# Loads at the front of a hybrid Fourier and retention layer: x from the fifth tile on and the rotation's tables issued after head 0's weights, the Fourier constants after head 1's

## The diff under test

The loads u = 4 to 7 waited for slice 4 of w_ada and u = 8 on for head 0's weights; now u = 4 on all wait for head 0's weights. The tables of the rotation (cos, sin) were issued right behind head 0's weights; now GpSimd waits until these have landed. The three Fourier constants (M, CS, w_fourier) were issued next; now they follow head 1's weights, which wait for the norm of load 11. The loads of the constants get semaphores of their own, and each user waits for what it reads.

```diff
@@ sp_program
     for u in range(20):
         g, t = u // 4, u % 4
         if u == 4:
-            q.wait_ge(("wada4",))
-        if u == 8:
             q.wait_ge(("winr0", 0))
         if u >= 12:
             q.wait_ge(("xn0", u - 12))
@@ pool_program
     load_head(0, 0)
-    for out, in_ in ((M.COS, M.cd["c_cos"].rearrange("p (t d) -> p t d", t=NT)),
-                     (M.SIN, M.cd["c_sin"].rearrange("p (t d) -> p t d", t=NT)), (M.Mbf, M.cd["c_M"]),
-                     (M.CSbf, M.cd["c_CS"]), (M.wfbf, M.wf_d.rearrange("g c d -> c g d"))):
-        dma(out=out, in_=in_).then_inc(s.up("const", s.total.get("const", 0), by=16), 16)
+    q.wait_ge(("winr0", 0))
+    dma(out=M.COS, in_=M.cd["c_cos"].rearrange("p (t d) -> p t d", t=NT)).then_inc(s.up("cos", by=16), 16)
+    dma(out=M.SIN, in_=M.cd["c_sin"].rearrange("p (t d) -> p t d", t=NT)).then_inc(s.up("sin", by=16), 16)
 
     q.wait_ge(("xn0", 11))
     load_head(0, 1)
+    dma(out=M.Mbf, in_=M.cd["c_M"]).then_inc(s.up("const_M", by=16), 16)
+    dma(out=M.CSbf, in_=M.cd["c_CS"]).then_inc(s.up("const_CS", by=16), 16)
+    dma(out=M.wfbf, in_=M.wf_d.rearrange("g c d -> c g d")).then_inc(s.up("const_wf", by=16), 16)
@@ pe_program, E of fourier
+            q.wait_ge(("const_M",))
@@ pe_program, AB (head 1, fourth step)
-            q.wait_ge(("const", 64))
+            q.wait_ge(("const_CS",), ("const_wf",))
@@ R (rotation)
-            q.wait_ge(("qkv", b, h, 4 * p + 3), ("const", 64))
+            q.wait_ge(("qkv", b, h, 4 * p + 3), ("cos",), ("sin",))
```

## The computation

```python
def layer(x, c, ctx, c_ctx, ...):             # x (16, 2048, 1024), ctx (16, 256, 1024), f32
    shift, scale, gate = split(silu(c) @ w_ada + b_ada, 3)          # w_ada (1024, 3072)
    h_c = modulate(rms_norm(ctx, g_pre), shift_c, scale_c)
    _, _, qc, kc, vc, _ = split(h_c @ w_in)                         # w_in (1024, 3072)
    ret_c, st_fwd, st_bwd = bidirectional_retention(qc, kc, vc, ..., zero, zero)
    h = modulate(rms_norm(x, g_pre), shift, scale)
    f_in, f_gate, q, k, v, r_gate = split(h @ w_in)
    q, k = axial_rotary(q, row, col) * QK_SCALE, axial_rotary(k, row, col)
    ret, _, _ = bidirectional_retention(q, k, v, ..., st_fwd, st_bwd)   # 4 heads of 128
    mixed = real(fft2(f_in by groups of 128, axes=(sequence, channel)))
    y = concat([(mixed @ w_fourier) * silu(f_gate), gated_retention(ret, r_gate)]) @ w_out
    return x + gate * rms_norm(y, g_post)
```

## Where the time went without the edit

| | us |
|---|---|
| median of 3 runs | 757.28 (756.56 to 759.56) |
| the profiled execution, span of its slowest core (core 7) | 756.6 |
| spans of all cores | 745.9 to 756.6 |
| PE (TensorE) busy | 615.8 (81%) |
| ACT (ScalarE) busy | 407.8 (54%) |
| DVE (VectorE) busy | 406.4 (54%) |
| POOL (GpSimd) busy | 107.9 (14%) |

### One profiled run, no edit

One profiled execution on the slowest core, in us unless ns is written; L12 is line 12 of the kernel. 1 busy time (PEld: TensorE's weight loads), 2 busy tenths in 40 slices (PEclk: granted clock), 3 DMA queues, 4 the chain that ended last, 5 costly groups with the idle time before them and its releaser, 6 DMA issues.

```text
span 756.6 us, 13631 instructions; the slowest of 8 cores (745.9 to 756.6 us)
## 1 busy us (share of the span) xinstructions
PE 615.8 (81%) x4272; PEld 358.9 (47%) x4272; DVE 406.4 (54%) x929; ACT 407.8 (54%) x779; POOL 107.9 (14%) x301
## 2 busy tenths in 40 slices
PE   0327667879979897799888899989898888799994
PEld 0214345645656555445444455646455555354441
DVE  2033655775766662412366666776767633122776
ACT  6036944383473762654677657482847636542332
POOL 4000011322113121000011132212131210000000
PEclk9999978999999999999999999999999999999998
DMA  8999538059986028440199987003000086400784
GB/s 184 180 205 307 88 42 127 1 61 190 168 130 96 2 32 127 125 80 1 57 206 215 187 129 101 2 1 113 1 2 1 1 144 104 88 1 1 226 302 167
DMA packets 30305, 79.35 MB, mean 105 GB/s; under 512 B 2966, under 2 KB 13462, under 8 KB 30108
## 3 DMA queue, kind: packets, MB, share of 16 engines
q1 hardware_dynamic: 14988, 49.62, 26.4%
q0 software_dynamic: 15248, 28.88, 25.7%
HBM read 77.99 MB, written 25.17 MB: 136 GB/s over the span
## 4 chain that ended last, share of the span: by engine, by line
PE 58%; DVE 12%; DMA 11%; issue 9%; ACT 8%; POOL 1%; DVEq 1%; SPq 0%; ACTq 0%; POOLq 0%
PE ps L627 14%; PE ps L697 11%; PE ps L511 7%; PE ps L634 6%; ACT R L865 6%; DMA R<-w_in 6%; DVE R L1065 4%; PE ps L611 4%; DMA R<-R 4%; DVE R L1057 3%; DVE R L1062 2%; PE ps L566 2%; PE ps L654 2%; DMA R<-x 1%; PE ps L644 1%
## 5 line engine op out<-in xcount | busy, mean ns | idle before, releaser
L865 ACT ACTIVATE R<-ps 128x512 bf16<-128x512 f32 (+6 forms) x366 | 217.3, 626 | 289.0 <-PE ps L627 106.0
L627 PE MATMUL ps<-R 128*128 128x384 bf16 x1024 | 194.1, 340 | 18.9 <-DMA R<-w_in 9.8
L627 PEld LDWEIGHTS ps<-R 128*128 128x128 bf16 x1024 | 99.1, 101 | 82.5 <-issue 30.8
L1065 DVE SCALAR_TENSOR_TENSOR R<-R,ps 128x128 f32<-128x128 f32 x240 | 83.2, 347 | 72.5 <-PE ps L654 40.5
L1057 DVE TENSOR_TENSOR R<-R 128x1024 bf16<-128x1024 bf16 (+4 forms) x212 | 111.9, 567 | 17.0 <-ACT R L865 6.3
L697 PE MATMUL ps<-R 128*128 128x512 bf16 x512 | 113.3, 379 | 0.0
L475 POOL CAST R<-R 128x128 bf16<-128x128 f32 x240 | 72.6, 303 | 240.3 <-DVE R L1065 240.2
L865 ACT ACTIVATE R<-R 128x512 bf16<-128x512 bf16 (+7 forms) x164 | 96.1, 624 | 8.6 <-DMA R<-x 4.4
L1057 DVE TENSOR_TENSOR R<-ps,R 128x512 bf16<-128x512 f32 (+2 forms) x82 | 50.6, 634 | 75.6 <-PE ps L540 66.0
L697 PEld LDWEIGHTS ps<-R 128*128 128x128 bf16 x512 | 49.3, 98 | 57.4 <-issue 0.9
L865 ACT ACTIVATE R<-ps,R 128x128 bf16<-128x128 f32 (+1 forms) x138 | 56.4, 516 | 26.1 <-DVE R L1065 24.8
(11 more groups left out here) (70 smaller groups left out, 512.2 us busy)
## 6 DMA issues: line engine op xcount, KB each, us to landing
R<-x SPq DMA_DIRECT2D x48, 512.0 KB, 7.0
out<-R POOLq DMA_DIRECT2D x16, 512.0 KB, 9.0
out<-R SPq DMA_DIRECT2D x16, 512.0 KB, 4.4
R<-w_in POOLq DMA_DIRECT2D x6, 1024.0 KB, 18.7
R<-w_ada POOLq DMA_DIRECT2D x8, 512.0 KB, 24.3
R<-w_out POOLq DMA_DIRECT2D x2, 2048.0 KB, 18.5
R<-R SPq DMA_DIRECT2D x64, 64.0 KB
R<-ctx SPq DMA_DIRECT2D x4, 512.0 KB, 13.7
```

The costliest lines, as they stand in the source:

```text
L627: ins = e.matmul(ps[t % 2][:, 0:384], M.hT[:, ic, t * 128:(t + 1) * 128], W(ic, 1024 + h * 512, 1408 + h * 512), start=ic == 0, stop=ic == 7)
L865: return e.activation(out=out, in_=in_, func=func, **kw)
L1065: return e.scalar_tensor_tensor(out=out, in0=in0, scalar=sc, in1=in1, op0=op0, op1=op1)
```

## Timing with the edit

Run time went up by 0.79%.

| | before | with the change |
|---|---|---|
| median, us (4 runs each) | 757.92 (756.56 to 759.56) | 765.21 (763.77 to 765.43) |
| ratio to before | | 1.0079, 95% interval 1.0059 to 1.0099 |
| profiled execution, spans of the cores, us | 745.9 to 756.6 | 755.6 to 761.4 |
| mean of the eight spans, us | 752.1 | 759.1 |

The change makes the kernel slower by 0.79%, 6.0 us. The busy times hardly move (TensorE 615.8 to 616.1 us, ScalarE 407.8 to 408.0); what grows is a wait. The rows give busy us, mean ns of one, then the idle time before them and what ended it: the group with ScalarE's operations on x and the one of TensorE's projections, first in the page before, then in the page after.

What follows compares the result with a forecast made beforehand. The prediction took the chain of waits for head 0's weights, then x tile 8, as the bound, with transfer engines full. Tile 8's square 1.9 us later, partly absorbed in head 0, gave +1.2 us: 758.5 us, range 753 to 763.

Steps and rivals of the forecast that it cites:

- The weights: Start of head 0: without x tiles 4 to 7 beside them, its weights land at about 45 us instead of 52.4.
- The first projection: Head 0: ScalarE runs in program order, so first-projection evictions wait behind tile 7's square and early weights gain little.
- Tile 7: x loads: started at 45 us instead of 30, 2.0 MB x and 0.77 MB tables at 263 GB/s, landing near 57.
- The 2 us until the first bytes: Start of x tiles 4 to 7 at 45 us: 2 us pass before their first bytes.
- the transfer engines are full and stay so: DMA engines in the loading phase: shares of 0.97 to 1.05 persist, so the change mostly reorders bytes.
- From tile 7 to the eviction of its group: After tile 7 lands: square, root, scale and eight transposes, about 5 us; eviction at 62.3 us instead of 59.06.
- From there to tile 8's square: ScalarE after the eviction of tiles 4 to 7 at 62.3 us: tile 8 squared at about 64.1 instead of 62.25.
- The carry to the end: Rest of head 0 moves with tile 8: 1.9 us later, some absorbed in head 0, leaving +1.2 us.
- a later start of the Fourier constants costs nothing: Fourier constants: first read in head 1, so issuing them later costs nothing.
- The forecast's rival: Tiles 4 to 7 get 329 GB/s despite tables, tile 7 lands at 53 us, kernel about 755.2; no separate chance given.

## Review

### What the prediction had right and what it mis-sized

Forecast were 758.5 us, 753 to 763, most likely within 0.5% of the time before; measured were 765.21 us, above that, and 0.79% slower. The main cause of the 0.79% (6 us): the change releases two loads by one event, the landing of head 0's weights at 45.6 us in the mean of the cores. Tiles 4 to 7 of x, which all of head 0 waits for, and the tables of the rotation, needed only later, then share the DMA engines, and these had first stood partly idle. Tile 8's square, the next point of the chain, moved from 61.1 to 68.4 us in the mean of the cores, and the mean of the cores' spans went from 752.1 to 759.1 us. It is the meeting that costs, as each of three ways to undo it shows: with the x loads put back the kernel took 0.9972 of the time before; with the tables held back further, until tile 7 had landed, 0.9993; with GpSimd's wait for head 0's weights taken out, so that the tables go ahead of x, 1.0012 (0.9984 to 1.0040).

- The weights. It was forecast that without x beside them head 0's weights land at about 45 us instead of 52.4. The first projection started at 45.6 us in the mean of the cores, 52.3 before. Right.
- The first projection. It was forecast that early weights gain little, because ScalarE evicts the first projection only behind the square of tile 7. Right: the first eviction came at 62.4 us in the mean of the cores, 55.1 before, though the projection itself was run 6.7 us earlier.
- Tile 7. This is the step that failed. By the forecast, 2.0 MB of x and 0.77 MB of tables at 263 GB/s put the landing of tile 7 near 57 us. It was squared at 60.9 us in the mean of the cores. The term was mis-sized, since all bytes were given one price, that of a stretch of the kernel before in which 1.22 of 1.31 MB were x. On the slowest core a MB of the tables took 6.9 us of the engines and a MB of x 3.5 us, so the tables cost 5.4 us and not the 2.9 us of their bytes. The reason open to view in the program is that the tables are f32 in memory and bf16 once loaded, and the profile counts the bf16: their 0.79 MB are 1.58 MB read, at about 3.5 us per MB, the price of x. The price stood in the trace before: from 52.5 to 57 us GpSimd's loads had the engines nearly alone and moved 158 GB/s, which gives 5.0 us for 0.79 MB. Besides, 0.50 MB of later loads of x, 1.8 us, were moved before tile 7 was complete and were not in the sum. The 2 us until the first bytes were about right: that core's engines filled at about 47 us.
- That the transfer engines are full and stay so, so that the change mostly reorders bytes, was also wrong. On the slowest core their share was 0.82 from 40 to 45.7 us and 0.41 from 45.7 to 48; before, on the same core, it was 1.08 and 1.15. The tables could have been partly out of the way before x came, and the forecast did not ask for it. With GpSimd's wait taken out 0.43 MB of tables went before 45.7 us, into engines that had finished their part of the weights, and tile 7 was squared 5.6 us earlier on the same core.
- From tile 7 to the eviction of its group 5 us were forecast; the slowest core shows 4.8. From there to tile 8's square 1.8 us were forecast, and 2.7 are the mean. That term is short by under a microsecond.
- The carry to the end. That some of the delay is absorbed in head 0 (1.9 us became 1.2 us in the sum) did hardly hold: 7.3 us at tile 8 became 7.0 us in the mean of the spans and 6.0 us by the ratio. In the other kernels too the time follows tile 8's square: moved by +4.0 us with the x loads alone changed (+0.51%, 3.9 us), by -2.0 us with the x loads put back (-0.28%, 2.1 us), by -0.8 us with the tables behind tile 7 (-0.07%, 0.5 us). It follows less closely by +2.2 us without GpSimd's wait (+0.12%, 0.9 us) and by -4.1 us with tiles 4 to 7 released by slice 7 of w_ada (5.6 us between the means of two times each).
- That a later start of the Fourier constants costs nothing was right, and too little. With the x loads late and the tables right behind head 0's weights, the kernel took 1.0051 (1.0032 to 1.0071) of the time before with the constants behind the tables, and 1.0012 (0.9984 to 1.0040) with them behind head 1's weights: about 3 us, a size that the intervals leave loose. In the 15.7 us from 45.7 us on core 4, GpSimd's loads took 29.2% of the engines in the first of these and 12.7% in the second. The forecast credited nothing for it beside tiles 4 to 7. These two kernels differ in the semaphores of the constants too; in the kernel before, VectorE's first rotation waited 3.0 us for the last of the five constants (core 7, 70.1 us), but the chain that ended last does not pass there.
- The forecast's rival, by which x runs at 329 GB/s despite the tables and the kernel takes 755.2 us, did not come: beside the tables x got 1.01 MB in 8 us. Such a rate came where the two were mostly kept apart: without GpSimd's wait 317 GB/s and four tiles 1.6 to 1.8 us apart.

What stays open: of the 5.6 us that taking out GpSimd's wait gives tile 7, 3.0 us are the tables that went ahead; that the later loads no longer cut in before tile 7 is an inference from bytes, and was not tried by itself. Nor was a table load without the conversion to bf16, so that the conversion, and not GpSimd's queue as such, sets the price per MB is an inference from the equal price per number.

### What to carry to other kernels

A wait that orders a load "by need" has two effects: what it takes out of the way of the earlier load, and whom it meets when it is released. Two waits for one event start a race, and the urgent load pays for the other. A load that converts f32 to bf16 is to be counted by the f32 that it reads, twice what the profile shows for it: here 5.4 us and not 2.9. Before such a wait is added, it is worth looking at whether the engines would be idle without it: here the tables behind the weights, with no wait, filled a hole, and 0.43 of their 0.79 MB were through before x came; and releasing x one slice before the weights (about 38 us) gave 750.6 and 752.6 us beside 756.2 and 758.1.

### What the runs showed of the hardware

A load from f32 to bf16, issued by GpSimd, took about twice the engines' time per MB written of an f32 load issued by SyncE (6.9 against 3.5 us on core 4), and the same per number (13.9 against 14.1 us per million).

The tables' bytes began 5 us after their issue at 46 us on core 4 (none to speak of before 51), while those of x, issued at 45.5 us, began at about 47. Over the cores of that kernel it was 3 to 6 us. In the other kernels that issue the tables while x is moving it was about 4 to 5 us on core 4: issued at 47.2, 51.2 and 52.3 us, first bytes at about 51, 55 and 57. Which part of this is GpSimd's and which the busy engines' is not shown.

And the engines run empty before a load's landing is seen: of head 0's weights, used from 45.7 us on, the share of the engines on core 4 was 0.97 from 43 to 44 us, 0.32 from 44 to 45 and 0.01 from 45 to 46. From 40 to 45.7 us it was 0.82, against 1.12 where the tables stood behind the weights in the same queue, with no wait between.
